# Attention and the gMLP's input projections in one TensorE stream, with narrower local key tiles and a tanh-based gelu

### What does this kernel compute?

```python
def context_layer(x, mods, P):            # latent_layer is the same with neighbourhood_attention
    sh1, sc1, g1, sh2, sc2, g2 = mods     # six modulations from silu(c) @ w_ada + b_ada
    h = rms_norm(x, P['n_mix_pre']) * (1 + sc1) + sh1
    q, k, v, u, vb, ga, gb = in_projection(h, P)           # h @ w_in, 9216 columns
    o_a = context_attention(q, k, v)                       # 256 queries on 256 keys, 8 heads of 128
    o_b = spatial_gating(gelu(u), gelu(vb), P['ln_v'], P['w_s'], P['b_s'])
    m = sigmoid(ga) * (o_a @ P['w_pa']) + sigmoid(gb) * (o_b @ P['w_pb'])
    x = x + g1 * rms_norm(m @ P['w_o'], P['n_mix_post'])
    h = rms_norm(x, P['n_ffn_pre']) * (1 + sc2) + sh2
    y = (silu(h @ P['w_gate']) * (h @ P['w_up'])) @ P['w_down']
    return x + g2 * rms_norm(y, P['n_ffn_post']), k, v

# neighbourhood_attention: latent tokens lie on a grid of 16 rows of 64; a query of row r sees the
# 8 rows from clip(r - 4, 0, 8), 16 columns of each, with a learned bias, and all 512 cached keys.

def spatial_gating(u, vb, ln_g, w_s, b_s):
    vn = layer_norm(vb, ln_g)                              # over 1024 channels, chunks of 128 tokens
    s = einsum('gpq,bnqgc->bnpgc', w_s, vn) + b_s
    return u * s
```

### Which lines change?

1. The gMLP's projections become a generator, `gmlp()`, that is advanced some matmuls at a time behind each score tile of attention: 8 for a prompt tile, 3 or 4 for a latent one. Its groups use banks 6 and 7; the scores have two banks instead of three. Attention's `pv` of a tile comes after the next score tile, across units too. `MIX` records the order, and ScalarE and VectorE follow it.
2. Gelu is no longer one ScalarE operation: ScalarE squares, VectorE forms the inner term, ScalarE takes Tanh, VectorE multiplies (the result is twice gelu; the factor is taken out later). The layer norm's statistics come from `bn_stats` and `bn_aggr`, and its normalisation is spread over attention's units.
3. Of the 6 local key tiles, three are used with all 512 queries, the others with 384, 256 and 128. The tables are 2304 columns wide instead of 3072, and the host reverses the order of the token tiles on odd cores.
4. Tables go to two places of their own at 12 KB and 66 KB instead of ring slots; the slab list is reordered; `b_s` and `w_sT` are loaded later.

```diff
-        for h in range(NH):
-            slab(("bias", h), (biasT_d[h], 0, 6, 512))
-        AFTER_ATT = next(later)
-        slab_ada(*AFTER_ATT)
-        for c0 in (4096, 4608, 3072, 3584):
-            slab_in(c0)
-            G_ADA[c0] = next(later)
-            slab_ada(*G_ADA[c0])
+        slab_bias(0)
+        slab_bias(1)
+        G_ADA = [next(later) for _ in range(5)]
+        slab_ada(*G_ADA[0])
+        slab_in(4096)
+        slab_ada(*G_ADA[1])
+        slab_in(4608)
+        slab_ada(*G_ADA[2])
+        slab_in(3072)
+        slab_ada(*G_ADA[3])
+        slab_in(3584)
+        for h in range(2, 6):
+            slab_bias(h)
+        slab_ada(*G_ADA[4])
+        slab_bias(6)
+        slab_in(5120)
+        slab_bias(7)
...
+            elif key[0] == "bias":
+                put(key, (12, 66)[key[1] % 2], f"bias{key[1] % 2}", f"bias{key[1] % 2}")
...
+        WINDOW = [(0, 384), (0, 512), (0, 512), (0, 512), (256, 512), (384, 512)]
...
+            def gmlp():
+                gmlp_ada(G_ADA[0])
+                yield
+                for si, c0 in enumerate((4096, 4608)):
+                    w, = slab_in_use(("win", c0))
+                    for t in range(8):
+                        ps = group_bank("dve", "gv", si, t)
+                        for k in range(16):
+                            mm = T.matmul(ps[:, :], lhsT=hT[:, k, t * 128:(t + 1) * 128], rhs=w[:, k, :], start=(k == 0), stop=(k == 15))
+                            if k < 15:
+                                yield
+                        mm.then_inc(*tick("pe", "gv", si, t))
+                        MIX.append(("gv", si, t))
+                        yield
...
+                    slab_done(("win", c0))
+                    gmlp_ada(G_ADA[1 + si])
+                    yield
...
             for u, (h, q0, q, kts) in enumerate(UNITS):
...
-                    ps = bank(n_ % 3, "act", "exp", n_)
-                    mm = T.matmul(ps[:, 0:q], lhsT=ka, rhs=qT[:, h, q0:q0 + q], start=True, stop=(ba is None))
-                    if ba is not None:
-                        mm = T.matmul(ps[:, 0:q], lhsT=identb, rhs=bias[:, ba, :], start=False, stop=True)
+                    ps = bank(n_ % 2, "act", "exp", n_)
+                    mm = T.matmul(ps[:, a:b], lhsT=ka, rhs=qT[:, h, q0 + a:q0 + b], start=True, stop=(j is None))
+                    if j is not None:
+                        mm = T.matmul(ps[:, a:b], lhsT=identb, rhs=bias[:, 0, BIAS_AT[j]:BIAS_AT[j] + b - a], start=False, stop=True)
                     mm.then_inc(*tick("pe", "S", n_))
-                    if behind:
+                    if n_ > 0:
                         pv(*behind)
+                    if q0 < 512:
+                        some(8)
+                    else:
+                        m = n_ - 32
+                        some((m + 1) * 264 // 80 - m * 264 // 80)
...
+            def gelu_square(i, g):
+                A.activation(out=tmp[i % 3], in_=banks[BK[g]][:, :], func=AF.Square, scale=0.044715 ** 0.5)...
+            def gelu_tanh(i):
+                A.activation(out=tmp[i % 3], in_=tmp[i % 3], func=AF.Tanh, scale=(2 / np.pi) ** 0.5)...
+            def gelu_inner(i, g):
+                V.scalar_tensor_tensor(out=tmp[i % 3], in0=tmp[i % 3], scalar=1.0, in1=banks[BK[g]][:, :], op0=ALU.add, op1=ALU.mult)...
+            def gelu_out(i, g):
+                V.scalar_tensor_tensor(out=dst, in0=tmp[i % 3], scalar=1.0, in1=banks[BK[g]][:, :], op0=ALU.add, op1=ALU.mult)...
+                if g[0] == "gv":
+                    V.bn_stats(out=BNS[:, g[2], g[1] * 6:(g[1] + 1) * 6], in_=dst)...
```

More of the change, by code:

```diff
@@ L164, in emit_program @@
         junk = bf(66 * KB, 2048)
-        tmp = [f32(70 * KB + i * 2 * KB, 512) for i in range(3)]
+        tmp = [f32(71 * KB, 512), f32(73 * KB, 512), f32(113 * KB, 512)]
+        tmp2 = tmp[:2] + [f32(68 * KB, 512)]
         junkH = bf(180 * KB, 2048)
@@ L172, in emit_program @@
         pt = [bf(108 * KB + i * KB, 512) for i in range(3)]
-        rc = [f32(112 * KB + i * 2 * KB, 512) for i in range(2)]
+        rc = f32(111 * KB, 512)
         kcT = bf(116 * KB, NH * 512).rearrange("p (h t) -> p h t", t=512)
@@ L339, in emit_program @@
                 kts = [(kTP[:, h, s_ * 256 + kt * 128:s_ * 256 + (kt + 1) * 128],
-                        VP[:, s_ * 2 + kt, h * 128:(h + 1) * 128], None) for kt in range(2)]
+                        VP[:, s_ * 2 + kt, h * 128:(h + 1) * 128], None, 0, 256) for kt in range(2)]
                 UNITS.append((h, s_ * 256, 256, kts))
         for h in range(NH):
-            kts = [(kTS[:, h, j * 128:(j + 1) * 128], VS[:, j, h * 128:(h + 1) * 128], j) for j in range(6)]
-            kts += [(kcT[:, h, j * 128:(j + 1) * 128], VC[:, j, h * 128:(h + 1) * 128], None) for j in range(4)]
+            kts = [(kTS[:, h, j * 128:(j + 1) * 128], VS[:, j, h * 128:(h + 1) * 128], j) + WINDOW[j] for j in (1, 2, 3, 0, 4, 5)]
+            kts += [(kcT[:, h, j * 128:(j + 1) * 128], VC[:, j, h * 128:(h + 1) * 128], None, 0, 512) for j in range(4)]
             UNITS.append((h, 512, 512, kts))
+        MIX = []
         FFN = [(0, 0, 0), (0, 1, 0), (0, 0, 1), (0, 1, 1)]
@@ L379, in sp_program @@
                     n += 1
+            sp.wait_ge("pe", "slab", ("bias", 6))
+            S.dma_start(out=BS_flat, in_=bs_d[0, :].partition_broadcast(128)).then_inc(*tick("bs", "in", n=16))
             def gates_out(i):
@@ L459, in pool_program @@
                     pool.wait_ge("pe", "slab", k)
+                if key == ("bias", 1):
+                    pool.wait_ge("pe", "kc", 7)
+                    pool.wait_ge("pe", "k", 7, 0)
+                if key == ("win", 512):
+                    pool.wait_ge(PLACE[("ada", 0, 3)][1], "landed", ("ada", 0, 3))
                 if key == ("wpa", 0):
@@ L484, in pool_program @@
                     G.dma_start(out=VC, in_=cv_d.rearrange("(t p) f -> p t f", p=128)).then_inc(*tick("vc", "in", n=16))
-                if key == ("win", 4096):
+                if key == ("ada",) + M_ADA[(0, 0)]:
+                    pool.wait_ge("pe", "slab", ("bias", 6))
                     G.dma_start(out=wsT, in_=wsT_d).then_inc(*tick("ws", "in", n=16))
@@ L677, in pe_program, with group_bank, gmlp_ada @@
             pe.wait_ge("vc", "in")
+            def group_bank(engine, *group):
+                return bank(next_bank([6, 7]), engine, *group)
+            def gmlp_ada(ms):
+                n = ADA_NO[ms]
+                w, = slab_in_use(("ada",) + ms)
+                ps = group_bank("dve", "ada", n)
+                for r in range(4):
+                    for q in range(4):
+                        mm = T.matmul(ps[32 * q:32 * q + 32, :], lhsT=csb[:, 4 * q + r, :], rhs=w[:, 4 * q + r, :],
+                                      start=(r == 0), stop=(r == 3))
+                mm.then_inc(*tick("pe", "ada", n))
+                slab_done(("ada",) + ms)
+                MIX.append(("ada", ms))
@@ new lines, in gmlp_ada_small @@
+            def gmlp_ada_small(ms):
+                n = ADA_NO[ms]
+                pe.wait_ge("dve", "ada", n)
+                ps = group_bank("dve", "adaT", n)
+                for j in range(4):
+                    mm = T.matmul(ps[:, 2 * j:2 * j + 2], lhsT=rtile[:, j * 128:(j + 1) * 128], rhs=sel, start=True, stop=True)
+                mm.then_inc(*tick("pe", "adaT", n))
+                MIX.append(("adaT", ms))
+            def gmlp():
+                turn[0] = 0
+                gmlp_ada(G_ADA[0])
[11 more added lines that the diff above has]
+                        yield
+                        if t == 0:
+                            gmlp_ada_small(G_ADA[si])
+                            yield
+                    slab_done(("win", c0))
+                    gmlp_ada(G_ADA[1 + si])
+                    yield
+                for si, c0 in enumerate((3072, 3584)):
+                    w, = slab_in_use(("win", c0))
+                    for j in range(4):
+                        for tb in range(2):
+                            ps = group_bank("dve", "gu", si * 4 + j, tb)
+                            for k in range(16):
+                                mm = T.matmul(ps[:, :], lhsT=w[:, k, j * 128:(j + 1) * 128], rhs=hT[:, k, tb * 512:(tb + 1) * 512],
+                                              start=(k == 0), stop=(k == 15))
+                                if k < 15:
+                                    yield
+                            mm.then_inc(*tick("pe", "gu", si * 4 + j, tb))
+                            MIX.append(("gu", si * 4 + j, tb))
+                            yield
+                            if j == 0 and tb == 0:
+                                gmlp_ada_small(G_ADA[2 + si])
+                                yield
+                    slab_done(("win", c0))
+                    gmlp_ada(G_ADA[3 + si])
+                    yield
@@ L678, in pe_program, with some, pv @@
+            projections = gmlp()
+            def some(n):
+                for _ in range(n):
```

(154 more changed lines are left out.)

78 lines of the change are left out of this document (22 added, 56 removed).

### What does the profiler show before the change?

One profiled execution on the slowest core, in us unless ns is written; L12 is line 12 of the kernel. 1 busy time (PEld: TensorE's weight loads), 2 busy tenths in 40 slices (PEclk: granted clock), 3 DMA queues, 4 the chain that ended last, 5 costly groups with the idle time before them and its releaser, 6 DMA issues.

```text
span 2058.0 us, 22175 instructions; the slowest of 8 cores (2047.8 to 2058.0 us)
## 1 busy us (share of the span) xinstructions
PE 1858.2 (90%) x8955; PEld 873.9 (42%) x9124; DVE 453.9 (22%) x748; ACT 339.6 (17%) x683; POOL 138.1 (7%) x141
## 2 busy tenths in 40 slices
PE   0546999787998999999899999999999999999998
PEld 0423554322444444444455444444444444444443
DVE  0421221443144121221356210100101010011024
ACT  1300211254321111011154200000000000011010
POOL 1100000001000001000001000000000000000000
PEclk9877999788999999999999999999999999999999
DMA  9999579628999877889575965556666552654747
GB/s 228 148 156 178 93 119 148 104 46 114 124 132 147 125 111 109 125 126 172 105 182 143 123 80 68 70 71 82 82 82 82 69 74 46 97 95 71 126 100 265
DMA packets 230996, 237.76 MB, mean 116 GB/s; under 512 B 3632, under 2 KB 218736, under 8 KB 226288
## 3 DMA queue, kind: packets, MB, share of 16 engines
q0 software_dynamic: 219248, 182.72, 64.6%
q1 hardware_dynamic: 10496, 45.22, 6.6%
q10 hardware_dynamic: 1152, 8.39, 1.0%
HBM read 398.03 MB, written 21.00 MB: 204 GB/s over the span
## 4 chain that ended last, share of the span: by engine, by line
PE 84%; DMA 10%; DVE 2%; issue 2%; another core or an unknown queue 2%; ACT 1%; POOL 0%; DVEq 0%; ACTq 0%; POOLq 0%
PE bank L543 57%; PE bank L826 15%; DMA big<-w_ada 5%; DMA big<-w_in 5%; PE bank L544 4%; PE bank L597 1%; DVE big L1177 1%; PE bank L524 1%; PE bank L685 1%; PE bank L536 1%; DMA big<-w_o 1%; PE bank L686 1%; PE bank L697 1%; PE bank L781 1%
## 5 line engine op out<-in xcount | busy, mean ns | idle before, releaser
L543 PE MATMUL bank<-big 128*128 128x512 bf16 x5686 | 1303.3, 378 | 29.7 <-DMA big<-w_in 14.8
L543 PEld LDWEIGHTS bank<-big 128*128 128x128 bf16 x5818 | 569.3, 98 | 699.9 <-issue 39.6
L826 PE MATMUL bank<-big 128*128 128x512 bf16 x1380 | 302.6, 379 | 2.7 <-DVE big L1326 1.2
L826 PEld LDWEIGHTS bank<-big 128*128 128x128 bf16 x1408 | 137.7, 98 | 167.6 <-issue 1.7
L1326 DVE TENSOR_TENSOR big<-bank,big 128x512 bf16<-128x512 f32 x88 | 60.9, 692 | 540.3 <-PE bank L544 538.3
L544 PE MATMUL bank<-big 128*128 128x512 bf16 x422 | 159.1, 377 | 0.9
L1014 ACT ACTIVATE big<-bank 128x512 f32<-128x512 f32 x88 | 52.5, 597 | 542.1 <-PE bank L544 542.1
L524 PE MATMUL bank<-big 128*32 128x512 bf16 x384 | 31.1, 453 | 104.8 <-DMA big<-w_ada 104.8
L1038 DVE COPY big<-bank 128x512 f32<-128x512 f32 x24 | 16.6, 690 | 326.3 <-PE bank L524 326.1
L969 ACT ACTIVATE big<-bank 128x512 bf16<-128x512 f32 x64 | 38.2, 597 | 287.6 <-PE bank L544 287.6
L1338 DVE TENSOR_TENSOR big<-bank,big 128x512 f32<-128x512 f32 x32 | 22.1, 691 | 237.7 <-ACT big L1021 229.9
(11 more groups left out here) (128 smaller groups left out, 809.4 us busy)
## 6 DMA issues: line engine op xcount, KB each, us to landing
big<-w_ada POOLq DMA_DIRECT2D x24, 2048.0 KB, 24.5
big<-w_in POOLq DMA_DIRECT2D x18, 2048.0 KB, 32.5
big<-w_gate POOLq DMA_DIRECT2D x22, 1024.0 KB, 11.7
big<-w_up POOLq DMA_DIRECT2D x22, 1024.0 KB, 15.8
big<-w_down POOLq DMA_DIRECT2D x14, 1408.0 KB, 11.9
big<-xin SPq DMA_DIRECT2D x2, 4096.0 KB, 33.6
big<-xin SPq DMA_DIRECT2D x8, 1024.0 KB, 6.0
x1s<-big ACTq DMA_DIRECT2D x8, 1024.0 KB, 4.8
```

The source lines that it names most:

```text
L543: T.matmul(ps, lhsT=lhs(k), rhs=rhs(k), start=(k == 0), stop=False)
L826: mm = T.matmul(ps[:, :], lhsT=actT[t // 4][:, k0 + k, (t % 4) * 128:(t % 4 + 1) * 128], rhs=w[:, k, :], start=(kk == 0 and k == 0), stop= ...
```

### How long did it take before?

| | |
|---|---|
| median of 3 runs | 2057.69 us (2056.36 to 2064.34) |
| the profiled execution: its own time | 2059.08 us |
| span in its trace, slowest core | 2058.0 us (all cores 2047.8 to 2058.0) |
| TensorE matmuls busy | 1858.2 us, 90% |
| VectorE, ScalarE busy | 453.9 us (22%), 339.6 us (17%) |
| share of TensorE in the chain that ended last | 84% |
| share of DMA in that chain | 10% |

### What was predicted before the run?

TensorE's work was taken to bound the mixed stage: start near 412, plus 182 of matmuls, plus 17 for VectorE and late tables, ends near 611 instead of 644 us, 33 us less; so 2026 us, range 2006 to 2050.

### Did it help?

New time over old: 1.0284, so slower.

| | before | after |
|---|---|---|
| median | 2060.24 us (2056.36 to 2064.34, 4 runs) | 2121.43 us (2114.76 to 2461.70, 4 runs) |
| ratio, 95% interval | 1 | 1.0284 (1.0252 to 1.0315) |
| span of the profiled execution, core 7 | 2054.5 us | 2113.7 us |
| TensorE busy in it | 91% | 88% |
| VectorE busy in it | 453.9 us | 499.5 us |

The account below looks back on a forecast made before the run.

Parts of the forecast that it names:

- The start: Start of the mixed stream: two slabs, modulation and 4096, land near 412 us, so TensorE waits some 26 us.
- TensorE's own work: Mixed stream: prompt 10.4, latent heads 51.8, projections 110.6 and modulation slabs 9 us of TensorE, together 182 us where 258 pass.
- The step that failed: Prompt part of the mixed stream: VectorE nearly full, 64 us against TensorE's 70, its chain holding one of two banks; 12 us allowed.
- The end: Spatial gating after the mixed stream: paced by VectorE as before, 18.43 of 22 us.
- The rival named for the slower side: Gelu on ScalarE: tanh and exp share no table, two 1283 ns loads per group, 82 us, kernel near 2107 us; slower 0.07.
- Late tables: Mixed stream: 5 us allowed for tables that come late.

### Why was the prediction wrong?

The forecast was 2026 us, some 33 us faster; the kernel became some 58 us slower. Against the forecast the mixed stream was 72 us too long and the spatial part 25, and the start was 6 us better. Point by point:

- **The start.** The prediction said that the first projection would wait some 26 us for two slabs, until 412. TensorE waited 18.0 and 9.4 us, until 406.3. The length was right by luck: the slab of 4096 was issued at 367.6 us and not near 380 or later, and took 38.6 us to land and not 25.44, and the two errors cancel. That attention would start 8 us earlier than before was not foreseen.
- **TensorE's own work.** The prediction summed both kinds of matmuls to 182 us. With the mixing undone and all eight banks in use, seven projection groups took 24.33 us, 0.217 us a matmul, so the projections' price is sound. It is a lower bound and no more: it takes the clock as full, and in the mixed stream the granted clock was 0.92 and 0.90.
- **The step that failed** is the wait for VectorE and the two banks, of which the prediction says "I allow 12 us for that". The mixed stream measured 271 us where 199 were forecast (182, 12 for VectorE, 5 for tables); TensorE's waits for `gelu_out`, VectorE's last step of gelu, and for the exp came to 61.0 us. The prediction compared busy sums, 64 us of VectorE against 70 us of TensorE in the prompt part. VectorE's sum was right (66.3 us measured), but the part took 107 us. A projection bank is given back only after a square on ScalarE, a step on VectorE, a tanh on ScalarE and a step on VectorE, and on VectorE these steps queue behind a reciprocal (1.75 or 3.37 us), its product and in the latent part two norm pairs (2.6 us). In the prompt part this ring takes 5.35 us against TensorE's 4.1; in a latent head TensorE once stood still for 7.30 us. Since TensorE has one order for both kinds of work, a full projection bank stops attention too. The prediction left out a second way altogether: on ScalarE the tanh stands in front of the next exps, so when gelu's first VectorE step is late, TensorE waits for an exp; that was 28.2 of the 61.0 us, in pieces of up to 5.4. The latent part, in which VectorE is busy only 67.6 of 164 us, took 52 us more than TensorE's own work there, some 112.
- **The main cause**, then, is that gelu's short steps queue behind attention's reciprocal and the norm pairs on VectorE. With the reciprocal replaced by a copy the kernel's ratio to the one before falls from 1.0284 to 1.0052; with gelu taken off VectorE, at the price of 63 table loads on ScalarE, to 1.0098; with nothing but the norm pairs moved behind gelu's last step, to 1.0172.
- **The end.** The prediction said that the spatial part would be as before. It is 38.5 us and not 13.4: 14.29 us of waiting for `w_sT`, which is queued behind a slab that waits for the last projection, and 8.65 for a copy that stands behind the last head's reciprocal and norms. With the transfer issued earlier the ratio is 1.0223, some 13 us less. The change itself loads `w_sT` later, and the prediction put nothing for it.
- **The rival named for the slower side**, that tanh and exp do not share a table, so that 64 loads of 1283 ns stand among the exps, gave 2107 us, not far from the measured time, and was not what happened. In the mixed stream the exp has two loads and the tanh none. The page "ScalarE: Activation LUTs" of the Trainium skill, section "Table sets: the hidden batching unit", lists tanh in the set of exp; the trace agrees. With gelu as one ScalarE operation, which did bring the loads about, the kernel was still some 38 us faster than the changed one.
- **Late tables**, for which the sum had 5 us: no wait for a table is among the changed kernel's waits in the mixed stream.

Was mixing the wrong idea, or only its order? With the mixing undone, and the norm pairs and `w_sT` moved, the ratio is 0.9960. Taking the gains of the norm pairs' and `w_sT`'s moves alone (1.1% and 0.6%) from 1.0284 leaves 1.011 as an estimate for a mixed stream with both, if they add up, so the mixing as it is ordered here still costs some 1.5%. Not tried was a mixed stream in which gelu goes ahead of the reciprocal, in which the tanh gives way to the exps, or which has more than two projection banks; whether one of these would beat the unmixed kernel (0.9884 with eight banks) is open.

### What carries over to other kernels?

When two kinds of work share one in-order engine, price the return of the buffers, not the busy sums: follow one group through every engine that must touch it, with what stands ahead of it in each one's order, and compare that time with the time until the buffer is wanted. Two buffers cover it only if it is shorter than one group. Do the same for every engine in between that serves both kinds of work: a tanh that waits in front of an exp stops attention as surely as a full bank does. Put short steps that give back a buffer ahead of long ones that do not, and follow every small transfer in its queue: it inherits the wait of whatever is in front of it.

### What did the runs show of the hardware?

A switch of tables on ScalarE cost one load and nothing beside it. In the kernel with the mixing undone, at the layer norm's square root (timeline: start, us, operation; L1031 is gelu's square, L1056 the square root, L1036 the tanh):

```profile
567.85 0.60 ACT L1031 ACTIVATE big<-bank 128x512 f32<-128x512 f32 x1 [4.65 <-PE bank L764]
568.46 1.28 ACT L1056 ACT_TABLE_LOAD   x1
...
569.76 0.21 ACT L1056 ACTIVATE big<-big 128x8 f32<-128x8 f32 x1
569.99 1.28 ACT L1036 ACT_TABLE_LOAD   x1
...
571.28 0.63 ACT L1036 ACTIVATE big<-big 128x512 f32<-128x512 f32 x1
```

The load begins 0.01 us after the operation ahead of it ends (567.85 + 0.60), and the next operation begins 0.02 us after the load. The Trainium skill, "ScalarE: Activation LUTs", section "What ACT_TABLE_LOAD costs", gives 1283 ns for the load, which agrees, and 1380 ns of drain with it, 2.66 us for a switch; the measured switch is 1.3 us, and the measurement decides.

VectorE's reciprocal of a 128x512 float32 tile takes 3.37 us, 4.8 times the 0.70 us of its products and additions on the same tile. In the mixed stream, where gelu's steps queue behind it, a copy in its place made the kernel 2.3% faster.
